# Twelve slots in place of six for the expert weight tiles in both expert loops, and expert tiles that lie contiguous per partition

### Which function is being tuned?

```python
N_EXPERTS = 16
EC_CAPACITY_FACTOR = 2
EXPERT_FF = D_MODEL            # 1024

def expert_choice_ffn(h, w_router, w_gate, w_up, w_down):
    B, n, D = h.shape
    cap = EC_CAPACITY_FACTOR * n // N_EXPERTS
    logits = jnp.einsum('bnd,de->bne', h, w_router).astype(jnp.float32)
    aff = jax.nn.softmax(logits, axis=-1)
    g, idx = lax.top_k(aff.transpose(0, 2, 1), cap)
    xs = jax.vmap(lambda hb, ib: hb[ib])(h, idx)
    a = jnp.einsum('becd,edf->becf', xs, w_gate)
    u = jnp.einsum('becd,edf->becf', xs, w_up)
    y = jnp.einsum('becf,efd->becd', jax.nn.silu(a) * u, w_down)
    y = y * g[..., None].astype(y.dtype)
    return jax.vmap(lambda yb, ib: jnp.zeros((n, D), yb.dtype).at[ib.reshape(-1)].add(yb.reshape(-1, D)))(y, idx)
```

### Which lines change?

In both expert loops the ring has 12 slots. Four of the six new ones lie in W (elements 0 to 8191), two in HT; W's small buffers move to higher offsets. The first pair of experts is issued ahead of SyncE's loop, since its loads into the new slots wait for other things than a spent tile: in W for the first bank of the mixer's output product, in HT for the last transpose into token order. After each loop the ring is narrowed to six slots again. The host lays out the expert matrices so that one tile is 8 KB in a row for each partition, where it was two rows of 4 KB.

```diff
 SLOTS = 6
+EXTRA = tuple(range(SLOTS, SLOTS + 6))
+FROM_W = 4
 class Ring:
-    def __init__(self, slots):
-        self.slots, self.at, self.pos = slots, {}, 0
-        self.used = [0] * slots
+    def __init__(self, slots, most=0):
+        self.order, self.at, self.pos = list(range(slots)), {}, 0
+        self.used = [0] * max(slots, most)
+    def widen(self, more):
+        at = self.pos % len(self.order)
+        self.order, self.pos = self.order[at:] + self.order[:at] + more, 0
+    def narrow(self, slots):
+        assert self.pos % len(self.order) == 0
+        self.order, self.pos = self.order[:slots], 0
...
+            r.widen(list(EXTRA))
             b.loop(); r.loop()
...
             b.end(NE // 2); r.end(NE // 2)
+            r.narrow(SLOTS)
...
             def slot(self, stage, i=0):
-                return ring[:, ring_plan.at[(stage, i)][0], :]
+                s = ring_plan.at[(stage, i)][0]
+                if s < SLOTS:
+                    return ring[:, s, :]
+                s -= SLOTS
+                return W[:, s * SLOT:(s + 1) * SLOT] if s < FROM_W else ht_flat[:, (s - FROM_W) * SLOT:(s - FROM_W + 1) * SLOT]
...
-        HTOK = wv(0, AC, D)
-        LG = wv(6144, AC, NE)
+        LAY = []
+        for a_tok, a_lg, a_at in ((9216, 16384, 16512), (8192, 18688, 19088)):
+            LAY.append((wv(a_tok, AC if a_tok == 9216 else TC, D), wv(a_lg, AC, NE),
...
-                with sp.Fori(0, NE // 2) as it:
+                def pair(it, first):
                     me.it = it
                     for e in range(2):
                         for m, name in enumerate(("w_gate_2", "w_up_2", "w_down_2")):
                             for j in range(4):
-                                src = flat[name][bass.ds(it * (2 * D) + (e * D + 2 * j * P), 2 * P), :]
-                                put((i, e, "w"), 4 * m + j, src.rearrange("(k p) n -> p k n", p=P),
-                                    lambda t: t[:, 0:2 * D].rearrange("p (k n) -> p k n", k=2))
+                                slot = ring_plan.at[((i, e, "w"), 4 * m + j)][0]
+                                if first and e == 0 and slot == EXTRA[0]:
+                                    me.it = None
+                                    sp.wait_ge(*me.full((i, "out", 0), 0))
+                                    me.it = 0
+                                if first and e == 0 and slot == EXTRA[FROM_W]:
+                                    me.it = None
+                                    sp.wait_ge(*me.full((i, "ht"), 2 * (AC if i == 0 else TC) - 1))
+                                    me.it = 0
+                                src = flat[name][bass.ds(it * (8 * P) + (4 * e + j) * P, P), :]
+                                put((i, e, "w"), 4 * m + j, src, lambda t: t[:, 0:2 * D])
                     me.it = None
+                pair(0, True)
+                with sp.Fori(1, NE // 2) as it:
+                    pair(it, False)
...
+                    for s in sets:
+                        act.wait_ge(*me.read((i, 1, "XT", s), after=NE // 2))
                     act.wait_ge(S["scattered_x"], 32 + 16 * NE)
...
+    for name in ("w_gate_2", "w_up_2", "w_down_2"):
+        given[name] = _np.ascontiguousarray(given[name].reshape(LAYERS, 4 * NE, 2, P, D).transpose(0, 1, 3, 2, 4))\
+            .reshape(LAYERS, 4 * NE, P, 2 * D)
```

More of the change, by code:

```diff
@@ L77 @@
 class Ring:
-    def __init__(self, slots):
-        self.slots, self.at, self.pos = slots, {}, 0
-        self.used = [0] * slots
+    def __init__(self, slots, most=0):
+        self.order, self.at, self.pos = list(range(slots)), {}, 0
+        self.used = [0] * max(slots, most)
         self.body = None
+    def widen(self, more):
[4 more added lines that the diff above has]
+        self.order, self.pos = self.order[:slots], 0
     def add(self, stage, n=1):
         for i in range(n):
-            s = self.pos % self.slots
+            s = self.order[self.pos % len(self.order)]
             self.at[(stage, i)] = [s, self.used[s], 0]
@@ L117, in plan @@
 def plan():
-    b, r = Ring(BANKS), Ring(SLOTS)
+    b, r = Ring(BANKS), Ring(SLOTS, SLOTS + len(EXTRA))
     def side(stage, t):
@@ L360, in build @@
         free = [sem(f"bank_free{i}") for i in range(BANKS)]
-        loaded = [sem(f"tile_loaded{i}") for i in range(SLOTS)]
-        used = [sem(f"tile_used{i}") for i in range(SLOTS)]
+        loaded = [sem(f"tile_loaded{i}") for i in range(SLOTS + len(EXTRA))]
+        used = [sem(f"tile_used{i}") for i in range(SLOTS + len(EXTRA))]
         names = ("params_loaded x_loaded0 x_loaded1 x_loaded2 x_loaded3 ctx_loaded cond_loaded cond2_loaded b1_done consts_loaded pos_loaded axial_loaded rev_stored bias_loaded0 "
@@ L459, in slot @@
             def slot(self, stage, i=0):
-                return ring[:, ring_plan.at[(stage, i)][0], :]
+                s = ring_plan.at[(stage, i)][0]
[3 more added lines that the diff above has]
+                return W[:, s * SLOT:(s + 1) * SLOT] if s < FROM_W else ht_flat[:, (s - FROM_W) * SLOT:(s - FROM_W + 1) * SLOT]
             def vacant(self, stage, i=0):
                 s, u, per = ring_plan.at[(stage, i)]
-                return [(used[s], self.grown(u, per))] if u > 0 else []
+                again = per > 0 and self.it is not None and not isinstance(self.it, int)
+                return [(used[s], self.grown(u, per))] if u > 0 or again else []
             def used_up(self, stage, i=0):
@@ L514, in build @@
         PT2 = wv(15360, AC, 512)
-        HTOK = wv(0, AC, D)
-        LG = wv(6144, AC, NE)
[L517 to L524, removed]
-        E = {}
[L526 to L536, removed]
+        LAY = []
+        for a_tok, a_lg, a_at in ((9216, 16384, 16512), (8192, 18688, 19088)):
+            LAY.append((wv(a_tok, AC if a_tok == 9216 else TC, D), wv(a_lg, AC, NE),
+                        W[:, a_lg + 96:a_lg + 96 + 3 * AC].rearrange("p (a b) -> p a b", a=3), W[0:NE, a_at:a_at + A]))
+        PA = W[:, 18816:18816 + 18 * 2 * AC].rearrange("p (e k) -> p e k", e=18)
+        CUR = W[:, 19040:19040 + 2 * 2 * AC].rearrange("p (e k) -> p e k", e=2)
+        TOP = W[0:NE, 19072:19080]
+        MK = W[0:NE, 19856:19856 + A]
+        RK = W[0:NE, 20624:20624 + A]
+        at = 12288
+        E = {}
+        o = SET["x"]
+        for key, size in (("P", TC * o["n"]), ("Pg", 2 * TC * P), ("XG", o["w"]), ("XS", 2 * o["w"]), ("SG", o["w"]),
+                          ("ACT", o["w"]), ("AT", o["w"]), ("Y", 2 * o["w"]), ("PT", 2 * TC * P)):
+            E[key + "x"] = W[:, at:at + size]
+            at += size
+        assert at <= 18688, at
+        ht_flat = HT[:, :, :].rearrange("p c t -> p (c t)")
         SBX = {s: SET[s]["w"] // P for s in SET}
@@ L543, in build @@
                 at += bufs * o["w"]
[L544 to L549, removed]
+        assert at <= 16384, at
+        TOPV = W[0:NE, 17280:17280 + CAPX + CAPC]
+        TOPI = W[0:NE, 17408:17408 + CAPX + CAPC].bitcast(mybir.dt.uint32)
+        TOPR = W[0:NE, 17536:17536 + 4 * P].rearrange("p (a c) -> p a c", a=4)
+        IDX = W[:, 18048:18048 + 2 * NE].bitcast(mybir.dt.uint32).rearrange("p (a e) -> p a e", a=2)
+        GATE = W[:, 18080:18080 + 2 * NE].rearrange("p (a e) -> p a e", a=2)
         def sect(name, v, n=DC):
@@ L626, in _ @@
                     put((i, "out", t), 0, *cols(I["w_out_2"][i], 256 * t, 256))
-                flat = {m: I[m][i].rearrange("e k n -> (e k) n") for m in ("w_gate_2", "w_up_2", "w_down_2")}
-                with sp.Fori(0, NE // 2) as it:
+                flat = {m: I[m][i].rearrange("e p n -> (e p) n") for m in ("w_gate_2", "w_up_2", "w_down_2")}
+                def pair(it, first):
                     me.it = it
@@ L686, in _ @@
                     .then_inc(S["axial_loaded"], 16)
+            HTOK = LAY[0][0]
             for k in range(AC):
@@ L827, in _ @@
                 sets = SETS[i]
+                HTOK, LG, L1, AT = LAY[i]
                 hx = lambda c: HT[:, c, 0:T]
```

### Where does the old version spend its time?

One profiled execution on the slowest core, in us unless ns is written; L12 is line 12 of the kernel. 1 busy time (PEld: TensorE's weight loads), 2 busy tenths in 40 slices (PEclk: granted clock), 3 DMA queues, 4 the chain that ended last, 5 costly groups with the idle time before them and its releaser, 6 DMA issues.

```text
span 3012.7 us, 28979 instructions
## 1 busy us (share of the span) xinstructions
PE 2762.8 (92%) x11796; PEld 1256.0 (42%) x11796; DVE 959.1 (32%) x1691; ACT 465.9 (15%) x970; POOL 107.5 (4%) x109
## 2 busy tenths in 40 slices
PE   7999899999999998998969999999699969999998
PEld 3543344434444444555523333333345523333333
DVE  6435530157853003554140000000237341222222
ACT  2121230010000003133121111111213221111110
POOL 1000000000000000000011111111000000000000
PEclk9899999999999999999979999999899989999999
DMA  8413302235656220110139999999611019999998
GB/s 318 172 39 117 108 26 84 84 112 213 245 214 238 81 84 28 35 56 1 56 128 363 369 370 361 367 366 365 241 56 56 28 39 376 385 366 389 389 385 316
DMA packets 204998, 604.66 MB, mean 201 GB/s; under 512 B 12080, under 2 KB 80304, under 8 KB 195648
## 3 DMA queue, kind: packets, MB, share of 16 engines
q1 hardware_dynamic: 193776, 574.52, 50.4%
q0 software_dynamic: 9696, 25.33, 2.9%
q10 hardware_dynamic: 1456, 3.86, 0.4%
HBM read 592.12 MB, written 14.70 MB: 201 GB/s over the span
## 4 chain that ended last, share of the span: by engine, by line
PE 65%; issue 16%; DMA 11%; DVE 6%; ACT 2%; POOL 0%; ACTq 0%; SPq 0%; DVEq 0%; POOLq 0%
PE ps L1555 63%; DMA ring<-in_w_up 5%; DMA expert_sums_x<-W 5%; ACT W L764 1%; DVE stat L1147 1%; DVE inv L1032 1%; PE ps L2078 1%; DVE W L1508 0%; DMA W<-expert_sums_x 0%; ACT W L777 0%; DVE W L1311 0%; DMA ring<-in_w_in 0%; PE ps L1663 0%; PE ps L1561 0%; DVE stat L1145 0%
## 5 line engine op out<-in xcount | busy, mean ns | idle before, releaser
L1555 PE MATMUL ps<-ring,W 128*64 128x512 f32 (+2 forms) x6240 | 908.8, 491 | 67.1 <-DMA ring<-in_w_up 34.1
L1555 PE MATMUL ps<-HT,ring 128*128 128x512 f32 (+1 forms) x2128 | 861.9, 567 | 25.2 <-ACT HT L752 21.1
L1555 PEld LDWEIGHTS ps<-HT,ring 128*128 128x128 f32 x2128 | 406.8, 192 | 475.9 <-issue 462.1
L1555 PEld LDWEIGHTS ps<-ring,W 128*64 128x64 f32 (+2 forms) x6240 | 326.6, 124 | 622.3 <-issue 427.2
L1555 PE MATMUL ps<-W 128*64 128x512 f32 (+10 forms) x952 | 320.3, 543 | 29.2 <-ACT W L777 21.0
L1555 PE MATMUL ps<-W,ring 128*128 128x512 f32 (+2 forms) x736 | 323.9, 599 | 10.2 <-DMA ring<-in_w_in 5.3
L988 DVE CUSTOM_DVE_ANT_0 prods<-ring,cond,pcol 128x1024 f32<-128x1024 f32 x208 | 266.9, 1283 | 29.7 <-DMA ring<-in_ada_w 14.0
L1555 PEld LDWEIGHTS ps<-W,ring 128*128 128x128 f32 (+2 forms) x736 | 136.8, 187 | 194.3 <-issue 191.2
L1555 PEld LDWEIGHTS ps<-W 128*64 128x64 f32 (+3 forms) x952 | 136.2, 171 | 183.0 <-issue 168.5
L1266 DVE SCALAR_TENSOR_TENSOR XC<-ps,mod,XC 128x512 f32<-128x512 f32 (+1 forms) x128 | 90.5, 717 | 365.5 <-PE ps L1555 324.8
L1438 DVE TENSOR_TENSOR W<-ps,W 128x512 f32<-128x512 f32 (+1 forms) x32 | 17.9, 558 | 561.0 <-PE ps L1555 561.0
(11 more groups left out here) (201 smaller groups left out, 1434.4 us busy)
## 6 DMA issues: line engine op xcount, KB each, us to landing
ring<-in_w_gate SPq DMA_DIRECT2D x139, 1024.0 KB, 7.7
ring<-in_w_up SPq DMA_DIRECT2D x139, 1024.0 KB, 8.6
ring<-in_w_down SPq DMA_DIRECT2D x139, 1024.0 KB, 10.1
ring<-in_ada_w SPq DMA_DIRECT2D x48, 1024.0 KB, 9.2
ring<-in_w_in SPq DMA_DIRECT2D x30, 1024.0 KB, 6.7
ring<-in_w_ada_rest SPq DMA_DIRECT2D x16, 1024.0 KB, 6.5
ring<-in_w_ada_first SPq DMA_DIRECT2D x8, 1024.0 KB, 15.5
ring<-in_w_out SPq DMA_DIRECT2D x8, 1024.0 KB, 5.1
```

What stands on the lines that cost most here:

```text
L1555: ins = nc.tensor.matmul(o, l, r, start=start, stop=stop)
```

### How long did it take before?

| | before |
|---|---|
| median of three runs | 3008.14 us |
| profiled execution: its time / its span | 3014.54 / 3012.7 us |
| PE busy | 2762.8 us (92%) |
| DVE busy | 959.1 us (32%) |
| ACT busy | 465.9 us (15%) |
| DMA moved | 604.66 MB, mean 201 GB/s |
| q1 (the ring's loads): packets, MB | 193776, 574.52 |
| granted TensorE clock, mean | 0.972 |

### What happened to the run time?

The changed kernel took 2932.57 us (median of four runs, 2928.67 to 2936.95) against 3008.73 us before (four runs as well).

A forecast was written before the change was run, and what follows sets the result against it. The prediction took TensorE's 54 us of tile waits as all there was to gain (floor about 2954 us), with DMA limiting the first loop. Savings of 26 + 18 = 44 us took 3008 to 2964 us, range 2947 to 2990.

The forecast's parts named there:

- TensorE's waits as the ceiling of the gain: Both expert loops: waits for expert tiles, 20.0 + 14.1 and 20.0 us, 54 in all, are removable; floor about 2954 us.
- The DMA engines as the second limit: First loop: DMA needs 571 us against TensorE's 545, 556 after early loads; some 8 of 34 us of waits stay.
- The head start of six tiles: Ahead of the first loop: six more tiles loaded early, 6.3 MB, take 15 us of loading off the DMA engines.
- The rows of 8 KB counted as nothing: Expert tile loads: rows of 8 KB were counted as no gain.
- The second loop, 18 us forecast: Second loop: twelve slots bridge the dips in DMA rate, TensorE becomes the limit, 18 of 20 us saved.
- The way to the other side: First loop: slower gathers and scatters cost TensorE 4 us per expert, 64 against 44 gained, 3028 us; slower 0.05.

### Why the gain was larger than predicted

**Main cause.** The time before was lost because a ring of six tiles doesn't last through the stretches in which TensorE gives no tile back: the DMA engines ran dry, and the reload came too late. In the first loop SyncE waits up to 9.6 us for a tile, while the x half of a product holds four of the six. In the second it waits up to 12.7 us, while TensorE gathers, turns and adds back rows by matmuls that use no tile. With two more slots in both loops and the rows of before the kernel took 2928.0 us against 3005.37, with six more 2928.86 against 3009.17, and with the new rows as well 2932.57 against 3008.73. The ring's depth alone gives the whole gain, and it is complete at eight slots. That these stretches are what sets the number is read from the traces (slices of 0 to 43 GB/s with a load issued at their end, and none with eight slots); the order in which tiles are given back wasn't changed by itself.

**The sum.** Between the two profiled executions lie 77.6 us: 54.7 of listed waits for tiles, of which the forecast counted 44, then 19.6 that no row lists, and 7.3 behind the first loop, less 4.0 by which TensorE starts that loop later. Each is taken up below.

**TensorE's waits as the ceiling of the gain: the step that failed.** The prediction took the 54 us in which TensorE was listed as waiting for expert tiles as all that could be won and set the floor at 2954 us. The two loops gave back 44.2 and 30.1 us, 74.3 in all, against 54.7 listed. The rest, 19.6 us over the 78 waits, is 0.25 us for each. A part of it is that the matmuls next to a wait are drawn longer than the same work in a full stream. TensorE's timeline shows it for one wait (start, length, idle before), first the kernel before, then the changed one:

```profile
1718.58 1.94 PE L1555 MATMUL ps<-ring,W 128*64 128x512 f32 x8 [0.44 <-DMA ring<-in_w_up]
1721.15 5.53 PE L1555 MATMUL ps<-ring,W 128*64 128x512 f32 x72 [0.63 <-DMA ring<-in_w_up]
```

```profile
1709.62 3.60 PE L1589 MATMUL ps<-W 128*64 128x512 f32 x16
1713.15 1.93 PE L1589 MATMUL ps<-ring,W 128*32 128x256 f32 x32
```

Before, eight records stand between two waits and the next stretch starts 2.57 us after they began; in the changed kernel 16 of them take 3.53 us to the next stretch, 1.77 for eight. So 0.80 us were lost where the row lists 0.63; that all of the 0.25 us comes about in this way is not shown. By the Trainium skill, "Perfetto Trace Analysis", section "Summary: the profiler window per engine type", the end that the profiler reports for a TensorE instruction is an estimate. The trace agrees: the eight matmuls beside a wait are drawn as 1.94 us, not 1.77. The direct measure is the period: 36.44 us per expert before, and 33.59 when nothing waits. With the bytes of every expert load halved and six slots kept, the kernel took 2933.82 us, so the changed kernel stands at TensorE's own time in the loops (in the second with its waits for VectorE, 13.6 us in every kernel, inside it).

**The DMA engines as the second limit: failed too.** The prediction read the DMA engines' busy share of 0.985 as need, 571 us of work in the first loop against 545 of TensorE. It took 15 us off for tiles loaded ahead, which leaves 556 and so 11 us more than TensorE's, and counted 8 us of waits that stay (in the second loop 2 more). None stayed. With twelve slots and the old rows the engines gave 397 GB/s in place of 369. A share near 1 came with 369 GB/s and with 400; only the rate told them apart. At the 410 GB/s of undisturbed slices the 36.44 us x 369 GB/s = 13.4 MB of an expert take an estimated 32.8 us, less than TensorE's 33.59 (and than 0.94 x 36.44 = 34.3, the figure that the rows of before give). It is a lower bound, since slices with gathers and scatters run below 410.

**The head start of six tiles: worth nothing, not 15 us of loading saved.** Holding back the six early loads of each loop until TensorE gave tiles back left the time at 2929.58 us, against 2932.57 with them. Since the engines were not the limit inside the loop, bytes moved ahead of it bought nothing. In the changed kernel the early loads even run beside the store of the context's token rows, which lands after 6.5 us where it took 3.7, and TensorE starts the first loop 4.0 us later (its wait for gathered rows is 8.7 us, 4.4 without the early loads, and 4.4 in the kernel before).

**The rows of 8 KB counted as nothing: right beside twelve slots, though no reason was given.** On top of twelve slots nothing can be measured (2932.57 us with them, 2928.86 without). With six slots they saved 20 us (2988.5 us against 3009.17), because a late tile then lands sooner. The Trainium skill, "Perfetto Trace Analysis", section "DMA Optimizations", expects larger transfers, 4 KB or 8 KB instead of 2 KB, to improve throughput. The trace agrees in direction, here from 4 KB to 8 KB per row: 410 to 424 GB/s in an undisturbed slice.

**The second loop, 18 us forecast, 30.1 measured.** The mechanism was as told, twelve slots bridge the dips and TensorE becomes the limit. The term was sized by listed waits and shares their error: 20.6 us were listed there.

**Not foreseen: 7 us behind the first loop.** TensorE's wait for the summed rows fell from 14.7 to 7.3 us. In the kernel before, 3.2 MB of ring loads for the next layer ran beside that transfer; with twelve slots they are done earlier, as the last expert uses the first six slots for its early tiles. With eight slots 11.4 us of that wait stay.

**The way to the other side didn't come about.** It was that longer queues of larger packets make gathers and scatters slower. They are: the scatter of the x rows lands after 10.4 us where it took 9.3, the gather after 10.4 where it took 7.7. Both are asked for early enough, and TensorE waits for neither inside the loop. The larger packets do it and not the longer queue: with twelve slots and rows of 4 KB they took 8.0 and 7.0 us, with six slots and rows of 8 KB 10.1 and 10.2.

### What carries over to other kernels?

Size a ring by the longest stretch in which its consumer gives nothing back, whether it holds tiles or works on something else, plus the time until a load issued at its end has landed. Here the stretches were 9.6 and 12.7 us in the two loops of the kernel before, and the gate loads issued at the end of one landed after 6.6 and 5.6 us, which makes 16.2 and 18.3 us. A tile of 1.05 MB takes 2.56 us at 410 GB/s: six tiles are 15.4 us of loading, too few, and eight are 20.5, enough (an estimate, which fits the runs with six and eight slots; none had seven). Look at the slices of the DMA view for moments of no traffic. Beyond that, more slots buy nothing: eight were as good as twelve, and cost a third of the new space. Judge whether transfers are the limit by bytes over the best rate that undisturbed slices show, not by the busy share. And take what waits cost from the loop's period, against the period where nothing waits; the listed waits came to three quarters of it.

### What did the runs show of the hardware that was not expected?

The busy share of the DMA engines was 0.98 at 369 GB/s and 1.02 at 400 GB/s in the same loop, so it saturates well before the rate does; it also read 1.03 at 397 GB/s. Rows of 8 KB per partition reached about 424 GB/s in undisturbed slices where two rows of 4 KB held 410. The Trainium skill, "DMA: Bandwidth & Descriptors", section "Bandwidth", gives 425 GB/s for a transfer of 16 MB by a single core. The slices with 8 KB rows agree with it, here in a stream of 1 MB transfers.
